# A mixture of sixteen experts: the ring of weight panels laid out in threes instead of pairs

### What is the reference?

```python
hn  = rms_norm(h)                                                     # 272 x 1024
aff = softmax(einsum('btd,de->bte', hn, w_router), axis=-1)           # 272 x 16
top_aff, top_idx = top_k(swapaxes(aff, 1, 2), 34)                     # per expert
xg = hn[top_idx]
y  = einsum('becf,efd->becd', silu(einsum('becd,edf->becf', xg, w_gate))
                              * einsum('becd,edf->becf', xg, w_up), w_down)
out = rms_norm((h + zeros.at[top_idx].add(y * top_aff[..., None]))[meta:])
```

### What does the change do?

The ring's twelve slots lie in four groups of three: nine slots side by side from `mark1`, three from `low`. The small tiles of the expert stage move behind the nine. On the host an expert is four blocks of three slots, so that a group is one transfer of 6 MB with rows of 48 KB, with one semaphore (`group_loaded` 0 to 3) for slots 0 to 2, 3 to 5, 6 to 8 and 9 to 11. Blocks p = 0 to 3 of TensorE wait for groups 0, 1, 1 and 2, the down panel 8 for group 2, the panels 9 to 11 for group 3. The early load of slot 11 goes; expert 0 fills the slots from 8 downwards, and 9 to 11 together at the end. In expert 15, groups 0 and 1 come whole and the rest in the pieces that it had.

```diff
-    return 2 + e + ((4 if i == 0 else 3) if i < 2 and e else 0)
+    return (3, 3, 3, 1)[g] + e + ((4, 8, 0, 0)[g] if e else 0)
...
-        slots = [upper + 4096 * k for k in range(-2, 4)] + [mark1, mark1 + 4096, low, low + 4096, mark1 - 512 - 2 * DC * T, ARENA - 4096]
+        slots = [mark1 + 4096 * k for k in range(9)] + [low + 4096 * k for k in range(3)]
-        both = [arena[:, slots[2 * i]:slots[2 * i] + 8192] for i in range(5)]
+        three = [arena[:, slots[3 * g]:slots[3 * g] + 3 * 4096] for g in range(4)]
...
-            sp.dma_start(ring[11], a["experts"][0, 5][:, 4096:8192]).then_inc(slot11_loaded, 16)
...
                 if i >= 4:
-                    expert_panel(0, i - 2)
+                    expert_panel(0, 12 - i)
             for g in range(4):
                 panel(PANELS["conf_out"] + g)
+                if g == 0:
+                    expert_panel(0, 4)
                 if g == 1:
-                    sp.wait_ge(ev("gates_tanh"), after["gates_tanh"] + 2)
-                    expert_panel(0, 10)
+                    sp.wait_ge(ev("conf_ready"), after["conf_ready"] + 1)
+                    expert_panel(0, 3)
...
                     sp.wait_ge(ev("merged_ready"), after["merged_ready"] + 4)
-                    expert_panel(0, 0)
+                    expert_panel(0, 2)
             expert_panel(0, 1)
-            expert_panel(0, 7)
...
-            expert_panel(0, 6)
+            expert_panel(0, 0)
             sp.wait_ge(ev("ms_done"), after["ms_done"] + 1)
-            expert_panel(0, 8)
-            expert_panel(0, 9)
...
+            sp.dma_start(three[3], a["experts"][0, 3]).then_inc(group_loaded[3], 16)
+            pairs = lambda ap: ap.rearrange("p (x m) -> p x m", x=2)
+            edges = (0, 512, 1024, 2048, 3072, 4096)
+            for j, (lo, hi) in enumerate(zip(edges, edges[1:])):
+                if hi < 4096:
+                    sp.wait_ge(ev("first_parts"), after["first_parts"] + j + 1)
+                else:
+                    sp.wait_ge(ring_done[0], 1)
+                    sp.wait_ge(ring_done[1], 1)
+                sp.dma_start(pairs(three[0][:, 0:8192])[:, :, lo:hi],
+                             pairs(a["experts"][1, 0][:, 0:8192])[:, :, lo:hi]).then_inc(group_loaded[0], 16)
+            for j in range(4):
+                if j < 3:
+                    sp.wait_ge(ev("first_parts"), after["first_parts"] + 5 + j)
+                else:
+                    sp.wait_ge(ring_done[2], 1)
+                    sp.wait_ge(ring_done[3], 1)
+                for q in (2, 3):
+                    expert_panel(1, q, group_loaded[1], 1024 * j, 1024 * j + 1024)
+            for q in (4, 5):
+                sp.wait_ge(ring_done[q], 1)
+            sp.dma_start(three[1][:, 4096:], a["experts"][1, 1][:, 4096:]).then_inc(group_loaded[1], 16)
             for e in range(1, E):
...
+                for g in range(2 if e == 1 else 0, 4 if e + 1 < E else 2):
+                    for q in range(3 * g, 3 * g + 3):
+                        sp.wait_ge(ring_done[q], e)
+                    sp.dma_start(three[g], a["experts"][e, g]).then_inc(group_loaded[g], 16)
+            sp.wait_ge(ring_done[6], E - 1)
+            sp.wait_ge(ring_done[7], E - 1)
+            for j, arrived in enumerate((group_loaded[2], ev("last_up"))):
+                part = slice(2048 * j, 2048 * j + 2048)
+                sp.dma_start(pairs(three[2][:, 0:8192])[:, :, part],
+                             pairs(a["experts"][E - 1, 2][:, 0:8192])[:, :, part]).then_inc(arrived, 16)
+            for q, ends in ((8, ((0, 4096, ev("last8_loaded")),)), (9, ((0, 4096, group_loaded[3]),)),
+                            (10, ((0, 2048, ev("last10_loaded")), (2048, 4096, ev("last10_half")))),
+                            (11, ((0, 2048, ev("last11_loaded")), (2048, 3072, ev("last2_loaded")),
+                                  (3072, 4096, ev("last3_loaded"))))):
+                sp.wait_ge(ring_done[q], E - 1)
+                for lo, hi, arrived in ends:
+                    expert_panel(E - 1, q, arrived, lo, hi)
...
-            pe.wait_ge(pair_loaded[1], 32)
+            pe.wait_ge(group_loaded[2], 48)
...
-                    pe.wait_ge(pair_loaded[p], 16 * pair_arrivals(p, e))
+                    pe.wait_ge(group_loaded[(0, 1, 1, 2)[p]], 16 * arrivals((0, 1, 1, 2)[p], e))
...
-                pe.wait_ge(pair_loaded[4], i * 32 + 16 * pair_arrivals(4, s + 1))
                 down_panel(8)
+                pe.wait_ge(group_loaded[3], i * 32 + 16 * arrivals(3, s + 1))
                 down_panel(9)
...
-                pe.wait_ge(slot10_loaded, i * 32 + 16 * (s + 2))
                 down_panel(10)
-                pe.wait_ge(slot11_loaded, i * 32 + 16 * (s + 2))
                 down_panel(11)
...
-    experts = np.concatenate([gate_up, down], 1).reshape(E, 6, 2, P, 4096).transpose(0, 1, 3, 2, 4).reshape(E, 6, P, 8192)
+    experts = np.concatenate([gate_up, down], 1).reshape(E, 4, 3, P, 4096).transpose(0, 1, 3, 2, 4).reshape(E, 4, P, 3 * 4096)
```

More of the change, by code:

```diff
@@ L13 @@
+import math
 from contextlib import ExitStack
@@ L44, with arrivals @@
 ARENA = 57048
-def pair_arrivals(i, e):
-    return 2 + e + ((4 if i == 0 else 3) if i < 2 and e else 0)
+def arrivals(g, e):
+    return (3, 3, 3, 1)[g] + e + ((4, 8, 0, 0)[g] if e else 0)
 SQ = {"x": 0, "qk": 4, "o": 5, "mix": 6, "h": 11, "ffn": 15, "h1": 20, "conf": 24}
@@ new lines, in two_blocks @@
+        h_tok = small(2, D)
+        xt = small(2 * 512)
+        ysb, last_y = xt[64:64 + CAP, :], xt[0:CAP, 0:512]
+        ones_r = small(T)
+        ohg, ohs = small(2, CAP), small(2, CAP)
+        es, up_row = small(512), small(512)
+        lg, pos_t, aff = small(3, E), small(3, E), small(3, E + 1)
+        lmx, ssr, rst = small(3), small(3), small(3)
+        m8 = small(8)
+        ss = small(3, 4)
+        xg = small(DC, CAP)
+        top[0] = low + 3 * 4096
+        left, pos = cut(T), cut(T)
@@ L319, in two_blocks @@
+        top[0] = low + 3 * 4096
+        h_row = cut(2, 512)
+        hx = cut(EB, CAP)
         otT = [cut(S) for _ in range(2)]
         assert top[0] <= mark1
[L321 to L335, removed]
+        group_loaded = [ev(f"group{g}_loaded") for g in range(4)]
         ring_done = [ev(f"ring{k}_done") for k in range(RING)]
@@ L417, in _, with expert_panel @@
                 panel(PANELS["mid"] + i)
-            def expert_panel(e, q):
-                arrived = slot10_loaded if q == 10 else pair_loaded[q // 2]
-                sp.dma_start(ring[q], a["experts"][e, q // 2][:, q % 2 * 4096:q % 2 * 4096 + 4096]).then_inc(arrived, 16)
+            def expert_panel(e, q, arrived=None, lo=0, hi=4096):
+                at = q % 3 * 4096
+                sp.dma_start(ring[q][:, lo:hi], a["experts"][e, q // 3][:, at + lo:at + hi]).then_inc(
+                    group_loaded[q // 3] if arrived is None else arrived, 16)
             for i in range(8):
@@ L448, in _ @@
[L448 to L457, removed]
@@ L458, in _ @@
-            for e in range(1, E):
[L459 to L467, removed]
-                            sp.dma_start(in_parts(both[3])[:, :, part], in_parts(a["experts"][e, 3])[:, :, part]).then_inc(arrived, 16)
-                    else:
-                        sp.dma_start(both[i], a["experts"][e, i]).then_inc(pair_loaded[i], 16)
-                sp.wait_ge(ring_done[10], e)
-                if e + 1 < E:
-                    sp.dma_start(ring[10], a["experts"][e, 5][:, 0:4096]).then_inc(slot10_loaded, 16)
-                else:
-                    for lo, arrived in ((0, slot10_loaded), (2048, ev("last10_loaded"))):
-                        sp.dma_start(ring[10][:, lo:lo + 2048], a["experts"][e, 5][:, lo:lo + 2048]).then_inc(arrived, 16)
-                sp.wait_ge(ring_done[11], e)
-                if e + 1 < E:
-                    sp.dma_start(ring[11], a["experts"][e, 5][:, 4096:8192]).then_inc(slot11_loaded, 16)
-                else:
-                    for lo, hi, arrived in ((0, 2, slot11_loaded), (2, 3, ev("last2_loaded")), (3, 4, ev("last3_loaded"))):
-                        sp.dma_start(ring[11][:, 1024 * lo:1024 * hi],
-                                     a["experts"][e, 5][:, 4096 + 1024 * lo:4096 + 1024 * hi]).then_inc(arrived, 16)
@@ L1117, in _ @@
             ins.then_inc(ev("aff_turned"), 1)
-            pe.wait_ge(pair_loaded[1], 32)
+            pe.wait_ge(group_loaded[2], 48)
             for _ in range(6):
-                mm(psum[:, 1, :], ident, ring[2][:, 0:512], start=True, stop=True)
+                mm(psum[:, 1, :], ident, ring[6][:, 0:512], start=True, stop=True)
             pe.wait_ge(ev("pos_ready"), 1)
@@ L1184, in down @@
                         ahead()
-                    if q == 9 and e + 1 == E:
-                        pe.wait_ge(ev("last9_loaded"), after["last9_loaded"] + 16)
-                    elif q < 10:
-                        pe.wait_ge(pair_loaded[4], 16 * pair_arrivals(4, e))
-                    elif q == 10:
```

(8 more changed lines are left out.)

21 lines of the change are left out of this document (10 added, 11 removed).

### What does the profiler show before the change?

The page is one execution under the profiler, slowest core; times in us unless marked ns, Lnnn a source line. Parts: engine busy times, 40 slices in busy tenths (PEclk is TensorE's granted clock), DMA queues, the critical chain, the costliest instruction groups (busy, mean ns, idle before and its releaser), DMA issues.

```text
span 1791.1 us, 20952 instructions
## 1 busy us (share of the span) xinstructions
PE 1704.2 (95%) x8474; PEld 977.6 (55%) x8474; DVE 642.6 (36%) x1289; ACT 409.8 (23%) x797; POOL 32.2 (2%) x58
## 2 busy tenths in 40 slices
PE   9999999999999999999899999989899889988897
PEld 8778788887888888888623222322222222222232
DVE  3574466612759999941211101111010101111001
ACT  1143122201263544530111111111110111111112
POOL 4000000000000000100000000000000000000000
PEclk9999999999999999999999999999999999899999
DMA  5340244433453434276799999999999999999998
GB/s 187 118 188 13 83 157 148 163 148 116 166 191 118 168 133 169 104 291 249 304 374 433 433 425 436 430 430 433 431 430 430 430 431 435 430 432 428 432 432 335
DMA packets 36389, 523.07 MB, mean 292 GB/s; under 512 B 3880, under 2 KB 4072, under 8 KB 7784
## 3 DMA queue, kind: packets, MB, share of 16 engines
q1 hardware_dynamic: 35104, 511.75, 69.6%
q10 hardware_dynamic: 1224, 10.50, 1.6%
HBM read 521.12 MB, written 1.12 MB: 292 GB/s over the span
## 4 chain that ended last, share of the span: by engine, by line
PE 71%; DMA 24%; DVE 2%; SPq 1%; ACT 1%; another core or an unknown queue 1%; issue 0%; DVEq 0%; ACTq 0%
DMA arena<-in_experts 24%; PE psum L942 17%; PE psum L1282 13%; PE psum L593 12%; PE psum L1177 5%; PE psum L915 4%; PE psum L1026 3%; PE psum L1231 2%; PE psum L1007 1%; PE psum L1314 1%; PE psum L656 1%; PE psum L677 1%; PE psum L895 1%; PE psum L1201 1%; SPq L476 1%; PE psum L1296 1%
## 5 line engine op out<-in xcount | busy, mean ns | idle before, releaser
L1282 PE MATMUL psum<-arena 128*34 128x512 f32 x1792 | 409.1, 609 | 41.4 <-DMA arena<-in_experts 39.1
L2452 DVE SCALAR_TENSOR_TENSOR arena<-arena,psum 34x512 f32<-34x512 f32 x64 | 44.0, 687 | 758.2 <-ACT arena L1743 758.2
L942 PE MATMUL psum<-arena 128*128 128x272 f32 x1312 | 305.9, 392 | 0.0
L1282 PEld LDWEIGHTS psum<-arena 128*34 128x34 f32 x1792 | 106.2, 113 | 319.7 <-issue 272.9
L942 PEld LDWEIGHTS psum<-arena 128*128 128x128 f32 x1312 | 247.3, 189 | 53.1 <-issue 0.7
L1177 PE MATMUL psum<-arena 128*34 128x512 f32 x896 | 216.4, 639 | 9.8 <-DMA arena<-in_experts 9.8
L593 PE MATMUL psum<-arena 128*128 128x256 f32 x992 | 215.4, 378 | 0.0
L593 PEld LDWEIGHTS psum<-arena 128*128 128x128 f32 x992 | 187.3, 189 | 27.6 <-issue 1.2
L1177 PEld LDWEIGHTS psum<-arena 128*34 128x34 f32 x896 | 57.5, 118 | 157.7 <-issue 157.5
L1743 ACT ACTIVATE arena<-psum 34x512 f32<-34x512 f32 x64 | 37.9, 593 | 441.7 <-PE psum L1282 385.4
L2158 DVE SCALAR_TENSOR_TENSOR arena<-arena 128x272 f32<-128x272 f32 x240 | 111.0, 524 | 3.7
(11 more groups left out here) (444 smaller groups left out, 1367.2 us busy)
## 6 DMA issues: line engine op xcount, KB each, us to landing
arena<-in_experts SPq DMA_DIRECT2D x71, 4096.0 KB, 50.0
arena<-in_panels SPq DMA_DIRECT2D x91, 1024.0 KB, 4.8
arena<-in_experts SPq DMA_DIRECT2D x44, 2048.0 KB, 44.9
arena<-in_down_panels SPq DMA_DIRECT2D x8, 1408.0 KB, 5.9
arena<-in_experts SPq DMA_DIRECT2D x10, 1024.0 KB, 10.7
arena<-scr ACTq DMA_DIRECT2D x4, 2176.0 KB, 8.9
arena<-in_experts SPq DMA_DIRECT2D x4, 512.0 KB, 17.4
out<-arena SPq DMA_DIRECT2D x4, 256.0 KB, 2.1
```

The source lines that it names most:

```text
L942: ins = mm(pair[k][:, b, 0:T], slot8[k][:, c, b * P:(b + 1) * P], src[:, c, :], start=c == 0, stop=c == DC - 1)
L1282: ins = mm(psum[lo:lo + CAP, p % 2, :], xg[:, c, :], r_up[2 * p + x][:, c, :], start=c == 0, stop=c == DC - 1)
L2452: STT(es[gate_at, :], es[gate_at, :], 1.0, psum[gate_at, p % 2, :], ADD, MUL)
```

### How fast was the old version?

| | us |
|---|---|
| runs, median of 3 | 1792.47 |
| runs, lowest and highest | 1791.96, 1797.59 |
| profiled execution: its span | 1791.1 |
| profiled execution: TensorE busy, share of the span | 1704.2, 95% |
| profiled execution: bytes read from HBM | 521.12 MB |

### Faster or slower?

New time over old: 1.0045, so close to no change.

The changed kernel takes 1802.02 us (median; 1798.28 to 1807.25), the kernel before 1792.79 beside it (1791.09 to 1800.86). The ratio is 1.0045, 95% interval 1.0036 to 1.0054: slower by 8.1 us (6.5 to 9.7; the two medians lie 9.2 apart), where 6.6 was predicted. The sign is right, and the median lies within the range of 1793.0 to 1804.0. The profiled execution took 1804.79 us with a span of 1803.1.

What follows compares the result with a forecast made beforehand. Prediction: transfers bound the sixteen experts, not the part up to 896 us; at the end TensorE is in step with them. Terms -3.5 + 2.2 + 7.0 - 0.8 + 1.7 = +6.6 on 1792.5 gave 1799.1 us, range 1793.0 to 1804.0.

Steps and rivals of the forecast that it cites:

- Rows of 48 KB: Expert transfers: a 6 MB group takes 14.53 us, an expert 58.12, 0.25 less than before; -3.5 us in all.
- B: Groups from expert 1 to 15: price per transfer fades with row length, up to 8.3 us gained; same time, chance 0.13.
- C: Expert transfers: rows of 48 KB go as 32 + 16, so +11.4 us, 1803.9; chance 0.11.
- Fewer transfers: Expert loop: three transfers less per expert give nothing beyond the 0.25 us, as queued transfers land at byte pace.
- rival D: Expert transfers: the fixed price is paid in the queue too, 139 us, at most 41.4 winnable: 1751, faster; chance 0.03.
- First fill: Slot 11 now loads with slots 9 and 10 behind the norm sums: cost 0, 4.9 us without the idle cover.
- Conformer panels: Slots 4 and 3 now go between the conformer panels: cost 0, with 4.9 us as the far end.
- rival E: Conformer panels: a panel comes late behind slot 4 or 3, up to +4.9 us more, 1804.0; chance 0.03.
- Expert 1: Second half: group 2 also waits for slot 8, so the queue runs dry; +2.2 us, ends 0 and 3.3.
- The end: Expert 15: block on slots 2 and 3 waits for slot 5, +7.0 us; DMA waits vanish, -0.8; slow start, +1.7.
- rival A: Expert 15: no slow start, its idle being half as long as in the loop; +4.9 us, 1797.4; chance 0.17.
- That costs nothing: Middle loop: TensorE idles 7.0 us ahead of slot 2 once per expert, free because 8.4 us per expert is spare.

Runs made afterwards that it cites:

- Rows of 16 KB alone: Changed kernel with each 6 MB group still one transfer, its 48 KB rows laid out as three of 16 KB: 1811.1 us, ratio 1.009.
- the repetition: The changed kernel run once more with no edit: 1801.03 us, ratio 1.0048.
- slot 3 alone: Changed kernel, but expert 15's group 1 comes as slot 3, then slots 4 and 5, and TensorE's block waits only for slot 3: 1799.12 us, 1.0032.
- pieces in three experts: Changed kernel with experts 13 to 15 in pieces waited for singly, slot 8 apart: 1793.61 us; a second kernel also sending slots 4 and 3 later: 1793.57.
- slot 8 apart: Changed kernel, but in expert 1 slots 6 and 7 are issued when free and slot 8 behind them: 1799.7 us, ratio 1.004.
- the old ring with the joint wait: The kernel before, but in expert 15 TensorE's block on slots 2 and 3 also waits for pair 2: 1800.36 us, ratio 1.004.

### Why was the prediction right, step by step?

- **Rows of 48 KB, -3.5.** Right: the period was put at 58.12 and is 58.13 (group 1's landings release TensorE at 1231.88 and, eight experts on, at 1696.95). So the straight line through rows of 16 and 32 KB holds at 48 KB, and rivals B and C fall. Rows of 16 KB alone move the rest by +8.0.
- **Fewer transfers, nothing.** Right, and rival D falls with it: transfers that queue land at the pace of their bytes, 6.29 MB in 14.53 us. The Trainium skill, "DMA: Bandwidth & Descriptors", anatomy of one DMA, fits about 2.0 us plus the bytes to a DMA that GpSimd issues; the transfers here are SP's, so the prediction's estimate of over 80 us carries that figure over to another path. The landings show no such price in the queue. Where the queue ran dry the gap was 2.6.
- **First fill, 0.** Held: the window 890 to 900 is now full (0.92 against 0.24), and SP's next issue (line 460, at 902.00) comes after it. **Conformer panels, 0**, with rival E as the far end: E happens, but small. One panel came 0.2 us late here, 0.9 in the repetition, none in the kernel before.
- **Expert 1, +2.2.** The gap is 2.6 by the landings; closing it gave 2.5, 1.6 of it in the landings. The place is right, but the 3.3 that makes up the term was misread, and its size is luck. The prediction took it for the price of an empty queue. The parts issued ahead of that transfer, in the kernel before:

```profile
L457 SPq DMA_DIRECT2D arena<-in_experts x9: 539/540/657, 897.4 to 910.8; - x9
...
DMA to landing us min/median/max: 4.0/9.0/11.9
```

  The last part, issued at 910.8, landed 11.9 later, at 922.7. The queue was not empty at 919.38: the transfer landed 9.7 behind that part (932.4), at the pace of its bytes, and the 3.3 was time behind the parts. Rival D's 139 us stands on the same figure. What a late issue costs is shown by group 2 alone: 18.5 from issue to landing, 4.0 over its 14.53, of which 1.4 was the transfer before it.
- **The end, +7.0 - 0.8 + 1.7.** Landing to last matmul was put at 38.7 (7.0 + 1.7 + 30.0) and is 38.6; the idle time ahead at 3.4 and is 2.57; the slow start at 1.7 and is 2.2 (16.14 against 13.96), so that rival A falls. The last piece landed at 1784.8 by the trace, 8.9 us ahead of TensorE's end, as said (some 9), and, counted from the yardstick, 0.8 earlier than before (about 1).
- **The step that failed: "That costs nothing ... The cover of all this is the 8.4 us per expert that TensorE has spare."** The cover is used up. Idle time of 5.99 and a slow start of 2.26 are 8.25 of those 8.4; by the prediction's own figures, 49.75 of work, 7.0 of idle time and 1.7 of slow start are 58.45 and don't fit into 58.12. Inside the loop this is free, as the period shows. But it makes TensorE late in every expert, so that in expert 15 it has 2.57 to lose and not the 8.40 of the old ring. The sum came out although the place was wrong, because the last wait sets the end, whatever stands behind it. The prediction reads as if expert 15's wait for slot 5 were the loss, and by that slot 3 alone would give 7 to 8 back. It gave 3.1; it took pieces in three experts, with slot 8 apart, to give all back.
- **The sum.** From the yardstick, slot 5 of expert 15 lands 0.9 earlier than before (846.7 us against 847.5; -3.5 + 2.2 = -1.3 was predicted). From that landing to the last matmul's end TensorE takes 38.6 against 30.9, +7.7 (+7.9 predicted). Together +6.9 (6.6 predicted). The remaining 1.2 of the 8.1 lie ahead of that block: 0.2 to 0.9 are the panel's wait. Expert 0's first block, partly at the low clock, took 8.42 in this profile, and 7.08 in the profile before; but it was as slow in six of the new ring's eleven profiles, and in the old ring with the joint wait too (8.48), so that it can't be laid at the change. What is left there is open.

### What carries over to other kernels?

Where a stream of transfers and an engine run in step, as here, a coarser transfer can cost nothing per round and still take the engine's lead: price it at the end, by how far ahead of the last landing the engine was, and look one round back for the same wait before promising what undoing the last one gives. Long rows gave 0.25 us a round here while the stream was in the middle; the last rounds, as many as the engine needs to win back its lead, want small pieces with waits of their own. A refill that waits for the slowest of three slots must be checked once for the round in which the queue is shortest.

### What did the runs show that was not expected?

- The low clock moved. With matmuls in a 2.6-us wait the clock stayed at 1.00 and the rest was 2.0 us shorter; in a wait of 6 us they gave the next block its speed, and a slow stretch came some 25 us behind that block, on a busy TensorE (window 0.74). The Trainium skill, "TensorE: Matmul & The Clock Gate", section on HAM oscillation, tells of a matmul kernel that starts slow after each wait for DMA; the loop here agrees (9.31 behind 5.99 us of idle time), but that shifted stretch stands behind no such wait (the last one, 0.57 us, was 4 us before it), and in the first kernel with experts 13 to 15 in pieces two blocks run at 0.83 behind none. The cause was not tried.
- Two kernels of the same work differ by chance in expert 0's first block (7.08 or 8.4 to 9.9 us), so that single profiles were compared from that block on.
